# Level scores of two gated linear branches issued in three groups of two instead of six of one

## What was changed

For both branches the order of instructions on TensorE and VectorE is changed, and nothing else: levels 1 and 2, 3 and 4, 5 and 6 are issued back to back on TensorE, each pair at the place (or after the half block) of its second level; for `gl` 5 and 6 the place is behind the whole of `gate3_2`, where `gl` 6 was. VectorE makes both levels' operands first and picks two levels afterwards. The work of `last_decay`, `decayed`, `conv`, `merge` and the order `pick(gl, 5)`, `decayed(gl)`, `merge(3, 1)`, `conv(3)`, `silu_of(0)`, `silu_of(1)`, `pick(gl, 6)` stay as they were.

```diff
--- before.py
+++ after.py
@@ -998,20 +998,20 @@
                     pe.wait_ge(p_vec, 10)
                 mm(M[2][:, :], WA2[:, :], NT).then_inc(narrow_pe, 1)
                 rest(block)
+                block = parts("r_g", *H)
+                some(block, 2)
                 pe.wait_ge(*of_layer(gl.gate_in, 2))
                 scores(hg, 1)
-                block = parts("r_g", *H)
-                some(block, 2)
                 scores(hg, 2)
                 rest(block)
-                scores(hg, 3)
                 block = gate_parts(3, 0)
                 some(block, 2)
+                scores(hg, 3)
                 scores(hg, 4)
                 rest(block)
-                scores(hg, 5)
                 block = parts("m_q", *H)
                 some(block, 2)
+                scores(hg, 5)
                 scores(hg, 6)
                 some(block, 1)
                 decayed_keys(hg)
@@ -1027,22 +1027,21 @@
                 some(block, 1)
                 scores(gl, 0)
                 rest(block)
-                scores(gl, 1)
                 block = parts("m_o", *H)
                 some(block, 3)
+                scores(gl, 1)
                 scores(gl, 2)
                 rest(block)
                 branch_gemm(3, 0)
-                scores(gl, 3)
                 block = gate_parts(3, 1)
                 some(block, 3)
+                scores(gl, 3)
                 scores(gl, 4)
                 rest(block)
                 branch_gemm(3, 1)
                 block = gate_parts(3, 2)
-                some(block, 1)
+                rest(block)
                 scores(gl, 5)
-                rest(block)
                 scores(gl, 6)
                 branch_gemm(3, 2)
                 block = gate_parts(3, 3)
@@ -2196,22 +2195,22 @@
                 dve.wait_ge(*of_layer(gl.gate_in, 3))
                 stt(R(30)[:, 0, :], R(30)[:, 0, :], 0.0, R(31)[:, 0, :], ALU.min, ALU.subtract)
                 do(dve.tensor_tensor_scan(gl.Gc, reset, R(30)[:, 0, :], 0.0, ALU.mult, ALU.add))
-                pick(hg, 1)
                 level_diff(hg, 4)
                 gate_out("g_r", gl.GR)
                 level_mul(hg, 3)
+                level_mul(hg, 4)
+                pick(hg, 1)
                 pick(hg, 2)
                 level_diff(hg, 5)
-                level_mul(hg, 4)
-                pick(hg, 3)
                 level_diff(hg, 6)
                 gate_out("r_g", hg.GR)
                 level_mul(hg, 5)
+                level_mul(hg, 6)
+                pick(hg, 3)
                 pick(hg, 4)
-                level_mul(hg, 6)
                 last_decay(hg)
+                decayed(hg)
                 pick(hg, 5)
-                decayed(hg)
                 pick(hg, 6)
                 decayed_queries(hg)
                 states(hg)
@@ -2252,16 +2251,14 @@
                 do(dve.memset(CIN[:, :, 0:3], 0.0))
                 do(dve.memset(MONES, 1.0))
                 level_mul(gl, 1)
+                level_mul(gl, 2)
                 pick(gl, 0)
                 level_diff(gl, 3)
-                pick(gl, 1)
+                level_diff(gl, 4)
                 do(dve.tensor_copy(pr(17), Ur[:, S5_T, :]))
                 do(dve.tensor_copy(pr(18), Ui[:, S5_T, :]))
                 tt(Ur[:, :, :], Ur[:, :, :], PS[:, 8:8 + S5_T + 1, :], ALU.mult)
                 tt(Ui[:, :, :], Ui[:, :, :], PS[:, 8:8 + S5_T + 1, :], ALU.mult)
-                level_mul(gl, 2)
-                level_diff(gl, 4)
-                pick(gl, 2)
                 tt(pr(5), re_, re_, ALU.mult)
                 tt(pr(6), im_, im_, ALU.mult)
                 tt(pr(5), pr(5), pr(6), ALU.add)
@@ -2277,15 +2274,17 @@
                 tt(pr(19), pr(19), pr(5), ALU.mult)
                 level_mul(gl, 3)
                 level_mul(gl, 4)
+                pick(gl, 1)
+                pick(gl, 2)
                 level_diff(gl, 5)
                 level_diff(gl, 6)
-                pick(gl, 3)
                 merge(3, 0)
                 conv(0)
                 conv(1)
-                pick(gl, 4)
                 level_mul(gl, 5)
                 level_mul(gl, 6)
+                pick(gl, 3)
+                pick(gl, 4)
 
                 def silu_of(j):
                     dve.wait_ge(*of_layer(ms["mth_ready"], j + 1))
```

## The program it belongs to

```python
def chunk_gated_linear(q, k, v, log_g):          # 4 heads; head width 32 (GLA) or 64 (HGRN2)
    g_cum = jnp.cumsum(gc, axis=-2)              # per chunk of 64
    ...
    def step(s_st, inp):
        o_inter = einsum('bhtk,bhkv->bhtv', qb * exp(gb), s_st)
        diff = gb[:, :, :, None, :] - gb[:, :, None, :, :]
        decay = exp(where(causal, diff, -inf))
        att = einsum('bhtk,bhsk,bhtsk->bhts', qb, kb, decay)
        o = o_inter + einsum('bhts,bhsv->bhtv', att, vb)
        s_new = exp(g_end) * s_st + einsum('bhsk,bhsv->bhkv', kb * exp(g_end - gb), vb)
        return s_new, o
```

## Baseline

| quantity | value |
|---|---|
| time, median of 3 | 1973.26 us (1973.13 to 1976.54) |
| span of the profiled execution | 1971.6 us |
| TensorE matmul busy | 1939.8 us (98%), 12723 instructions |
| VectorE busy | 1214.5 us (62%) |
| ScalarE busy | 998.1 us (51%) |
| GpSimd busy | 1127.8 us (57%) |
| chain that ended last | PE 87%, DVE 7%, ACT 4%, issue 1% |
| TensorE line of that chain | `gemm` 68%, `mix` 18% of the span |

### One profiled run, no edit

The page is one execution under the profiler, slowest core; times in us unless marked ns, Lnnn a source line. Parts: engine busy times, 40 slices in busy tenths (PEclk is TensorE's granted clock), DMA queues, the critical chain, the costliest instruction groups (busy, mean ns, idle before and its releaser), DMA issues.

```text
span 1971.6 us, 33266 instructions
## 1 busy us (share of the span) xinstructions
PE 1939.8 (98%) x12723; PEld 1645.7 (83%) x12723; DVE 1214.5 (62%) x1850; ACT 998.1 (51%) x1696; POOL 1127.8 (57%) x1356
## 2 busy tenths in 40 slices
PE   7999999999999999999999999999999999999998
PEld 6788788888888788999887877888898887889987
DVE  5887778856143776556358787787631538665552
ACT  6754645345444545445455546353553545454444
POOL 5565554946835565655564555368585445656543
PEclk9999999999999999999999999999999999999999
DMA  6423333333422323333333233233343232333331
GB/s 185 112 75 82 85 82 87 90 104 112 145 86 77 97 86 102 102 100 99 101 98 81 71 86 81 76 92 87 116 136 113 73 93 87 99 99 101 102 102 70
DMA packets 197274, 190.88 MB, mean 97 GB/s; under 512 B 23738, under 2 KB 190204, under 8 KB 196732
## 3 DMA queue, kind: packets, MB, share of 16 engines
q1 hardware_dynamic: 196252, 186.66, 32.7%
q10 hardware_dynamic: 864, 2.10, 0.3%
HBM read 184.51 MB, written 3.15 MB: 95 GB/s over the span
## 4 chain that ended last, share of the span: by engine, by line
PE 87%; DVE 7%; ACT 4%; issue 1%; DMA 0%; DVEq 0%; POOL 0%; SPq 0%; ACTq 0%
PE gemm L682 68%; PE mix L682 18%; DVE work L1932 2%; DVE work_split L1941 1%; DVE work L1941 1%; ACT w_hi L1398 1%; DVE sums_raw L1932 1%; DVE gate_t L1941 1%; DVE h_lo L1941 0%; ACT work_split L1860 0%; PE mix L1264 0%; ACT merged_split L1861 0%; DMA work<-in_norm_mix_dram 0%; DVE w_raw L1932 0%; PE mix L925 0%
## 5 line engine op out<-in xcount | busy, mean ns | idle before, releaser
L675 POOL TENSOR_TENSOR w_lo<-w_raw,w_hi 128x256 fp32r<-128x256 f32 x676 | 579.9, 858 | 815.6 <-ACT w_hi L1398 815.6
L676 POOL TENSOR_TENSOR w_lo<-w_raw,w_hi 128x256 fp32r<-128x256 f32 x676 | 597.5, 884 | 0.0
L682 PE MATMUL gemm<-h_hi,w_hi 128*128 128x512 f32 x1312 | 519.0, 396 | 1.4 <-DVE h_lo L1941 1.2
L682 PE MATMUL gemm<-h_lo,w_hi 128*128 128x512 f32 x1312 | 511.1, 390 | 0.0
L682 PE MATMUL gemm<-h_hi,w_lo 128*128 128x512 f32 x1312 | 511.1, 390 | 0.0
L682 PE MATMUL gemm<-work_split,w_hi 128*128 128x512 f32 (+1 forms) x1552 | 448.7, 374 | 9.1 <-DVEq L2698 4.0
L1398 ACT ACTIVATE w_hi<-w_raw 128x512 fp32r<-128x512 f32 x676 | 379.2, 621 | 66.7 <-DMA w_raw<-in_w_in_dram 25.3
L682 PEld LDWEIGHTS gemm<-work_split,w_hi 128*128 128x128 f32 x1552 | 282.0, 189 | 61.6 <-DVEq L2698 4.8
L682 PEld LDWEIGHTS gemm<-h_hi,w_hi 128*128 128x128 f32 x1312 | 246.3, 188 | 61.4 <-issue 7.6
L682 PEld LDWEIGHTS gemm<-h_hi,w_lo 128*128 128x128 f32 x1312 | 246.3, 188 | 51.9
L682 PE MATMUL gemm<-work_split,w_lo 128*128 128x512 f32 (+1 forms) x776 | 289.1, 373 | 0.0
(11 more groups left out here) (358 smaller groups left out, 2726.1 us busy)
## 6 DMA issues: line engine op xcount, KB each, us to landing
w_raw<-in_mlp_w_dram SPq DMA_DIRECT2D x256, 256.0 KB, 2.7
w_raw<-in_w_in_dram SPq DMA_DIRECT2D x208, 256.0 KB, 2.8
w_raw<-in_xattn_w_kv_dram SPq DMA_DIRECT2D x64, 256.0 KB, 3.0
w_raw<-in_w_branch_dram SPq DMA_DIRECT2D x32, 256.0 KB, 2.7
w_raw<-in_w_out_dram SPq DMA_DIRECT2D x32, 256.0 KB, 2.7
w_raw<-in_xattn_w_q_dram SPq DMA_DIRECT2D x32, 256.0 KB, 2.8
w_raw<-in_xattn_w_o_dram SPq DMA_DIRECT2D x32, 256.0 KB, 2.7
w_raw<-in_w_in_dram SPq DMA_DIRECT2D x32, 128.0 KB, 3.4
```

What stands on the lines that cost most here:

```text
L675: pool.tensor_tensor(lo[:, 0:half], raw[:, 0:half], hi[:, 0:half].bitcast(F32), ALU.subtract)
L676: pool.tensor_tensor(lo[:, half:], raw[:, half:], hi[:, half:].bitcast(F32), ALU.subtract).then_inc(split_ready, 1)
L682: return pe.matmul(o, w, a, start=start, stop=stop, skip_group_check=True)
```

## Timing with the edit

Run time stayed within half a per cent, up by 0.2%.

| quantity | before | after |
|---|---|---|
| time, median of 17 runs | 1973.85 us (1972.84 to 1976.54) | 1977.68 us (1976.48 to 1978.80) |
| ratio after to before | | 1.002, 95% interval 1.0013 to 1.0026 |
| span of the profiled execution | 1971.6 us | 1976.3 us |
| TensorE matmul busy | 1939.8 us | 1937.7 us |
| TensorE waiting for the freeing of branch3_2's accumulators | none | 6.2 us in two waits |

The change makes the kernel 3.8 us slower by the medians. (The profiled executions stand 4.7 us apart; single executions lie up to 2.7 us from their medians.

A forecast was written before the change was run, and what follows sets the result against it. TensorE, busy in 98% of the span, was taken as the bound. Despite 2.5 to 5 us of saved switches, a later state_in adds 3 to 5 us over two layers: 1977.4 us, range 1971.5 to 1981.0.

The forecast's parts named there:

- a larger loss at the end of GLA: End of GLA: VectorE's work behind the later level 5 delays state_in despite TensorE's savings, 3 to 5 us more over two layers.
- The gain of twelve saved switches between large products and score products, 2.5 to 5 us: TensorE, both branches: three switches fall away per branch, twelve in all, at 0.2 to 0.4 us each.
- HGRN keeps its slack: HGRN branch: 1 to 2 us of slack stay at each wait.
- Level 5 done at 204 to 205 us, so pick 5 and pick 6 later than before: End of GLA: level 5 comes three units (8.2 us) later, less five saved switches, and VectorE can't take pick 5 before.
- the count back: End of GLA: counting back from the last transposes at 211.0 us, level 5 ended near 197.8 us in the old kernel.
- `state_in` 1.5 to 2.5 us later per layer: End of GLA: VectorE has no slack from pick 5 to pick 6, so pick 6 and state_in end 1.5 to 2.5 us later.
- Where the wait stands: End of GLA: TensorE waits for pick 6 at state_in, part of it earlier at branch3_2, whose accumulators merge(3, 1) frees.
- The other way out, a quicker chain on VectorE: VectorE, end of GLA: later picks and convolution run faster, 11.5 us shrink by 2, switches give 0.4 us each; near 1971.5 us.

## Afterwards

### Why the prediction was right

The forecast was 1977.4 us, slower than before, as the result of a gain on TensorE and a larger loss at the end of GLA; 1977.68 us was measured. The mechanism of the loss, VectorE's work held behind a later level 5, was right. That the number fits to 0.3 us is in part luck, because the clock's share was not in the sum and the place of the wait was another.

The main cause of the outcome is that level 5 of GLA is issued three weight units later, behind the whole of gate3_2. VectorE works in program order, and behind pick 5 it holds the merge that frees the accumulators of branch3_2; so TensorE, the engine that bounds the kernel, stands 3.1 us in each layer and then works at half clock for about 3.4 us in the first layer and 5.7 us in the second. Moving level 5 in the old kernel and nothing else gave 1980.75 us against 1974.0 us, with the same wait of TensorE behind the same merge, 2.78 and 2.75 us. Keeping the whole change, but moving that merge ahead of pick 5, pick 6 ahead of the last convolution, and on ScalarE the copy of the transposed keys ahead of a tanh that waits for that convolution, gave 1968.42 us, with none of these waits left.

- **The gain of twelve saved switches between large products and score products, 2.5 to 5 us.** Right, near its upper end. HGRN's half of the change alone gave 1971.55 us against 1973.91 us, that is 0.37 to 0.4 us a switch. With GLA's half freed of its waits, 5.6 us were gained in all; some 1 us of that is two small waits of the old kernel per layer, 0.28 us at level 3 and about 0.2 us at `state_in`. The Trainium skill, page "TensorEngine Tiling (Array Packing)", section "Key Properties", says that a change of tiling mode drains TensorE; the trace fits that, with a first product of 64 columns 0.31 us behind the last large one where large ones follow at 0.23 us, though no run parts a drain from other reasons for the slow start.
- **HGRN keeps its slack.** Right: no wait of TensorE was added in its stretch, in the changed kernel or with HGRN's half alone. How large the slack is, put at 1 to 2 us, no run measured.
- **Level 5 done at 204 to 205 us, so pick 5 and pick 6 later than before.** Right: pick 5 started at 204.78 us, and pick 6 ended at 215.64 us instead of 214.11 us. Two errors met here: the count back put the old end of level 5 at 197.8 us, where the old trace has it at 198.9 us (start 198.20, 0.69 long), and the work ahead of it then got 2.4 us shorter, where five saved switches had been put at 1 to 2 us.
- **`state_in` 1.5 to 2.5 us later per layer.** The size was right in the first layer, 1.73 us (214.22 to 215.95), but not by the path that was counted: pick 6 ended at 215.64 us, just ahead, and TensorE's own wait and slow products at branch3_2 set the start. In the second it was 2.97 us (1183.03 to 1187.74, less the 1.74 us that the first layer handed on). The term was mis-sized there because the fall of the clock was not in the sum: pick 6 was done at 1186.36 us, and it was the slowed branch3_2 that kept TensorE until 1187.74 us.
- **Where the wait stands.** Expected mostly at `state_in` and partly at branch3_2; all of it stood at branch3_2, 3.11 and 3.12 us. By the time TensorE had waited there and run slowly, pick 6 was done. The count that pick 6 sets `state_in` was still sound: with the merge alone moved ahead of pick 5, TensorE stood 3.81 us at `state_in` for pick 6 and the kernel took 1980.81 us.
- **The other way out, a quicker chain on VectorE.** The work from pick 5 to pick 6 did shrink, from 11.55 to 10.86 us, not by the 2 us that it would have taken. The picks had no part in it: every pick of levels 5 and 6 takes 1.32 to 1.38 us, in every run, and only those of levels 1 to 4 take half of that. The three summing steps of the last convolution went from 3.40 to 3.02 us and the two `silu_of` behind it from 2.26 to 1.42 us, while `decayed` went from 0.69 to 1.22 us.

With the merge and pick 6 moved ahead, and the copy on ScalarE left where it was, 1968.2 us was expected and 1977.70 us measured: TensorE then stood 2.85 us in each layer for that copy of the transposed keys. One late result held up three pieces of work that have nothing to do with it, in the order of two engines, and each showed only when the one before it was gone.

### What to carry to other kernels

When a producer is moved later, list what stands behind its consumer in that engine's program order, and what else that work releases: a buffer freed there can stop the bounding engine though it has nothing to do with the moved result. A wait of a few microseconds on TensorE should be priced with the clock that may fall behind it, which here cost half of the wait again or more. And a gain that a wait swallows is not lost: moving the blocked work ahead, on each engine in turn, brought back all of it.

### What the runs showed of the hardware

Waits of TensorE of about 2 to 3 us were followed by half its clock, 1.2 GHz, in some cases and not in others. Waits of 3.11 and 3.12 us in the changed kernel were each followed by 0.50, and so was one of 2.75 us in the second layer of the old kernel with level 5 alone moved; one of 2.78 us in the first layer of that same kernel left the clock at 1.00. In the kernel with the merge and pick 6 moved ahead, TensorE waited 2.85 us at `state_in` in the first layer and the clock held; after 2.86 us in the second it fell.

The change isn't needed for it. Every trace, that of the old kernel among them, has one or two falls elsewhere in the layers, behind waits of 1.95 to 2.71 us at places where all these kernels wait. In the old kernel a wait of 1.96 us ended at 690.22 us, and soon after it the clock was down (window, width, busy us of PE, PEld, DVE, ACT and POOL, then the clock, 0.50):

```profile
692.00:693.00 1.00, 1.00 (x4) 0.81 (x3) 0.93 (x3) 0.17 (x1) 0.00 (x0) 0.50 0.00 0
```

In the second layer a wait of 2.01 us at the same place left it at 1.00. The 40 slices of a page, 49 us each, don't show such a fall.

The price of the wait at branch3_2 in the changed kernel was 1.56 and 2.41 us of slower products in the two layers. In the kernel with the merge and pick 6 moved ahead it was about 2.7 us: from level 0 of GLA to its outputs the layer with the fall took 76.70 us and the other 73.70 us, where without any fall the second layer took 0.33 us longer (71.10 against 70.77 us, with all three pieces moved). The Trainium skill, page "TensorE: Matmul & The Clock Gate", section "Part 1: The HAM clock gate", says that the array has a full and a half clock and is throttled when idle; these runs agree, with 1.00 and 0.50. That this makes the slow kernels scatter more (1973.23 to 1979.43 us in one of them) fits, but was not tested.

A pick of 128x512 took 0.70 to 0.75 us on VectorE for levels 1 to 4 and 1.32 to 1.38 us for levels 5 and 6, in both branches and every run. GpSimd is not the reason. In the old kernel pick 4 of GLA was quick with GpSimd busy all the time, and pick 5 slow with GpSimd idle (POOL, the last busy time ahead of the clock):

```profile
194.40:195.12 0.72, 0.72 (x5) 0.60 (x4) 0.72 (x1) 0.00 (x0) 0.72 (x2) 1.00 0.88 303
202.56:203.93 1.37, 1.37 (x7) 1.13 (x6) 1.37 (x1) 1.28 (x3) 0.00 (x0) 1.00 0.67 164
```

Levels 5 and 6 copy runs of 2 and 1 neighbouring elements, the others runs of 4 and more; no run shows whether that is why.
